# One layer of a hybrid decoder trunk: head 0's weights loaded beside x, own keys and values waited for at their first use, up to seven probability tiles, and a planner with new costs and due times

## The chip, the cores and the metric

The kernel runs as one program on all 8 cores of one Trainium2 chip. Each core has a TensorE (PE), a VectorE (DVE), a ScalarE (ACT), a GpSimd (POOL) and a SyncE (SP), and each engine runs its own list of instructions in the order in which the program wrote it. The metric is the device time of the slowest core, in microseconds (us). Cores 2b and 2b+1 share batch b. Every core computes all keys, values and recurrence steps of its sequence, and every second block of 128 queries.

## The reference, cut to what matters

```python
h    = rmsnorm(x, norm_mix_g)                     # x: 4 x 4096 x 1024, float32
q, k, v, lru_u, lru_g = split(h @ w_in)           # 3 x 512 columns of attention, 2 x 512 of the LRU
# differential attention: 4 heads, two softmax maps (m = 0, 1) of 64 dims each, causal, ALiBi
p    = softmax(q0 k0^T + bias) - lam * softmax(q1 k1^T + bias)
attn = rmsnorm(p @ v, subln_g) * (1 - lambda_init)
# RG-LRU: conv of width 4, two gates from 8 blocks of 64 x 64, linear recurrence over time
u    = conv4(lru_u); r = sigmoid(u @ w_rg); i = sigmoid(u @ w_ig)
a    = exp(8 r log_sigmoid(L)); hs = scan(a, sqrt(1 - a^2) * i * u)
x    = x + concat(attn, hs * gelu(lru_g)) @ w_out
x    = x + relu(rmsnorm(x, norm_mlp_g) @ w_up)^2 @ w_down        # 4096 hidden
y    = rmsnorm(x, final_g)
```

## The kernel before, in words

All work is transposed: features lie on partitions, time runs along the free axis. The kernel has a mixed stage (norm of x, projections, attention, recurrence, output projection of three of four blocks of own tokens) and an MLP stage behind it. The change touches the mixed stage alone.

**x.** x comes in 8 chunks of 512 tokens, each in four transfers of 512 KB (`sp_x`). For chunk c, ACT squares each quarter (`act_sq`, L920, the item "sq"), PE sums the squares over features with a matrix of ones in two halves of four matmuls (`pe_ones`, L772, "ones"), ACT makes the reciprocal root (L927, L930, "rt"), and DVE writes the normed chunk into hT in four pieces (`dve_h`, L1145, "h"). There are four staging slots; chunks 4 to 7 wait for a slot's earlier chunk to be normed.

**Attention.** Piece n = 4 head + I, with I = 0 to 3, is the block of 512 own queries against 1024 (I+1) keys. The projections of n are k (two groups g of 512 keys, `pe_k`, L693), v (two groups, `pe_v`, L719) and q (L705); DVE moves them out of PSUM (L1154 and L1155 "kev", L1172 "vev", L1164 "qev"). `STEPS` lists all (n, map m, key block kb) steps: 16, 32, 48 and 64 steps for I = 0 to 3, 640 in all; `NSTART[n]` is the first step of n. A step is a score matmul "S" (L662, on the diagonal L664 as well) and up to four "PV" matmuls (L678). Two steps make a pair, which has one Exp on ACT (`act_exp`, L913). The scores of a pair lie in one of two PSUM tiles, the probabilities in one of three SBUF tiles `pt`. So S of pair p waits for Exp of pair p-2, and Exp of pair p waits for PV of pair p-3. In the kernel before, the first S of n waits for all keys of n, and the first PV for all values of n, own ones too. After the last pair come the sums of squares (L1122), the power -1/2 on POOL (`pool_rstd`, L609), the scaling (L1132, "attb"), a transpose on PE (L762, "attT") and its copy (L1138).

**Recurrence.** Eight rounds r of four channel groups: projection u (L732), its copy (L1188), conv (L941, L1200, L1205), gates gr and gi (L741), tanh and exp on ACT, one window per round with the square root (L976) between two table loads, scans on DVE (L1224, L1229), and the gelu gate g (L752).

**Weights.** They come as float32 pieces through three staging tiles `wst`: SP issues the piece (`sp_weights`, L509), POOL scales it by the norm's gain and casts it (`pool_weights`; L596 for q, k, v, L593 for u and g, L589 for the gates), and SP waits (L496) for the cast of three pieces before. Head 0's eight pieces are the first of this list. In SP's order they stand between the chunks: three of them behind chunk 0, five behind chunk 1, then the small position rows (`sp_aug`) and chunks 2 to 7, with `sp_aug(2)`, which waits for the scores of n = 0, between chunks 5 and 6.

**Start.** PE runs 40 matmuls of 256 columns (L860) once the constants `cbf` have landed. POOL, ACT and DVE then meet at a semaphore `start`, for which PE, ACT and DVE wait before their lists begin. POOL's list is: head 0's casts, the gates' casts, rstd(0), rstd(1), casts of u, rstd(2), casts of g, and so on.

**Planner.** `plan()` is a list scheduler, run when the program is built. It knows a cost for each item (`COST`), a transfer time `X_US` for a quarter of a chunk, needs, and a due step (`aim`), and it writes the order of PE, ACT and DVE. It takes the earliest engine that can work and picks by `rank`; items due more than `AHEAD` steps later aren't taken. It also deals out the two PSUM banks that all projections, sums, gates and transposes share. The orders are fixed in the program: if an instruction waits longer on the chip than in the plan, all behind it on its engine wait too.

## Time and profile before

| what | value |
|---|---|
| time, median of 3 runs | 1213.78 us (1213.19 to 1215.53) |
| profiled execution | 1214.76 us, span of its slowest core 1213.7 us |
| spans of the 8 cores | 1207.1 to 1213.7 us |
| busy PE, DVE, ACT, POOL | 1084.5, 692.9, 595.2, 152.8 us |
| mean granted TensorE clock, slowest core | 0.957 |
| idle time of ACT's Exp until PE's PV | 81.1 us |

Engines are listed by busy time and as tenths in 40 slices of the span (about 30 us each); PEclk is the share of full speed that TensorE was granted. A row of the timeline has a start, a busy time, the engine, the line, what is written from what, a count, and in brackets the idle time in front of it with what ended it.

### The profile page before, as it was taken

How to read it: one execution, taken by the hardware profiler on the slowest of the kernel's cores; microseconds unless marked ns; L12 is line 12 of the kernel's file. 1: busy time of each engine (PE TensorE's matmuls, PEld its weight loads, DVE VectorE, ACT ScalarE, POOL GpSimd, SP SyncE). 2: the span in 40 equal slices, each digit the busy share in tenths (PEclk: the TensorE clock that was granted, in tenths of full speed). 3: DMA queues.
4: the chain of work that ended last, by engine and by line, in shares of the span. 5: the costliest groups of instructions: out<-in, count | busy, mean ns of one | idle time of the engine just before them, and what ended most of it. 6: DMA issues, size and time to landing. Idle time of an engine off the chain costs nothing.

```text
span 1213.7 us, 22855 instructions; the slowest of 8 cores (1207.1 to 1213.7 us)
## 1 busy us (share of the span) xinstructions
PE 1084.5 (89%) x7464; PEld 603.0 (50%) x7464; DVE 692.9 (57%) x1371; ACT 595.2 (49%) x766; POOL 152.8 (13%) x220
## 2 busy tenths in 40 slices
PE   3778989898889789797899998999999999999994
PEld 1345646565556456565665543444444444444442
DVE  2575477778778887877843444543334344333456
ACT  3475777578797667887655642310230032013332
POOL 2000240000020000200031001520311032011000
PEclk7798989999899999999999989999999999999998
DMA  7951230000010000100048201640422052121016
GB/s 201 275 150 38 72 97 2 3 13 10 2 35 2 2 22 2 35 1 3 2 140 276 100 1 36 190 122 1 130 79 70 4 160 85 32 75 39 1 70 208
DMA packets 45953, 84.47 MB, mean 70 GB/s; under 512 B 4112, under 2 KB 8592, under 8 KB 45840
## 3 DMA queue, kind: packets, MB, share of 16 engines
q1 hardware_dynamic: 45840, 83.01, 22.2%
q8 instruction: 65, 1.06, 0.4%
q14 instruction: 48, 0.39, 0.1%
HBM read 74.61 MB, written 8.39 MB: 68 GB/s over the span
## 4 chain that ended last, share of the span: by engine, by line
PE 69%; DVE 14%; issue 6%; ACT 4%; DMA 4%; POOL 1%; SPq 1%; DVEq 1%; ACTq 0%; POOLq 0%
PE PS L842 18%; PE P L897 17%; PE P L678 6%; PE PS L662 6%; PE P L787 4%; PE P L693 4%; PE P L732 3%; PE P L719 3%; DVE area_l L1200 2%; DMA wst<-wqkv 2%; ACT pt L913 2%; PE P L752 2%; DVE hT L1324 2%; PE P L705 1%; DVE area_l L1229 1%
## 5 line engine op out<-in xcount | busy, mean ns | idle before, releaser
L913 ACT ACTIVATE pt<-PS 128x1024 bf16<-128x1024 f32 (+1 forms) x320 | 276.6, 893 | 134.3 <-PE P L678 81.1
L1043 ACT ACTIVATE QT<-PS 128x512 f32<-128x512 f32 x128 | 76.3, 597 | 310.2 <-PE PS L842 303.2
L662 PE MATMUL PS<-QT,KT 68*128 68x512 bf16 (+3 forms) x640 | 170.7, 354 | 30.6 <-ACT pt L913 28.9
L678 PE MATMUL P<-Vr,pt 128*128 128x129 bf16 x2176 | 174.0, 224 | 6.7 <-DVE att L1112 2.8
L678 PEld LDWEIGHTS P<-Vr,pt 128*128 128x128 bf16 x2176 | 146.1, 99 | 49.7 <-issue 13.6
L1370 DVE TENSOR_TENSOR hT<-P,hT 128x512 f32<-128x512 f32 x128 | 88.0, 691 | 120.3 <-PE P L897 120.3
L897 PE MATMUL P<-attn_mixT,Vr 128*128 128x512 bf16 x512 | 131.4, 379 | 1.9 <-DVE hT L1370 1.9
L897 PE MATMUL P<-lru_mixT,area_w 128*128 128x512 bf16 x512 | 131.4, 379 | 0.0
L842 PE MATMUL PS<-area_l,area_w 128*128 128x512 bf16 x512 | 111.2, 379 | 0.0
L662 PEld LDWEIGHTS PS<-QT,KT 68*128 68x128 bf16 x640 | 53.4, 99 | 76.7 <-issue 47.9
L609 POOL TENSOR_TENSOR sm<-sm,mhalf 128x4 f32<-128x4 f32 x16 | 18.0, 1126 | 520.5 <-DVE sm L1126 520.5
L1317 DVE SCALAR_TENSOR_TENSOR lru_mixT<-PS,QT 128x512 bf16<-128x512 f32 x64 | 44.3, 692 | 66.2 <-ACT QT L1043 66.2
L897 PEld LDWEIGHTS P<-attn_mixT,Vr 128*128 128x128 bf16 x512 | 50.0, 98 | 62.7 <-issue 2.8
L1317 DVE SCALAR_TENSOR_TENSOR attn_mixT<-PS,QT 128x512 bf16<-128x512 f32 x64 | 44.0, 691 | 64.3 <-ACT QT L1043 64.3
L897 PEld LDWEIGHTS P<-lru_mixT,area_w 128*128 128x128 bf16 x512 | 50.1, 98 | 60.4
L842 PEld LDWEIGHTS PS<-area_l,area_w 128*128 128x128 bf16 x512 | 50.0, 98 | 60.5
L693 PE MATMUL P<-hT,wqk_b 128*128 128x512 bf16 x256 | 67.9, 406 | 12.4 <-POOL wqk_b L596 7.4
L1200 DVE SCALAR_TENSOR_TENSOR area_l<-area_l,pv 128x512 f32<-128x512 f32 x96 | 73.3, 764 | 7.9 <-ACT area_l L941 1.1
L719 PE MATMUL P<-wqk_b,hT 128*128 128x128 bf16 x1024 | 67.0, 226 | 5.6 <-DVE KT L1155 4.1
L719 PEld LDWEIGHTS P<-wqk_b,hT 128*128 128x128 bf16 x1024 | 62.7, 101 | 12.5 <-issue 9.7
L842 PE MATMUL PS<-area_l,KT 128*128 128x512 bf16 x256 | 67.4, 387 | 1.2 <-DVE attn_mixT L1317 1.1
L732 PE MATMUL P<-hT,area_w 128*128 128x512 bf16 x256 | 64.9, 392 | 3.0 <-DVE Vr L1172 1.3
(113 smaller groups left out, 1375.2 us busy)
## 6 DMA issues: line engine op xcount, KB each, us to landing
wst<-wup SPq DMA_DIRECT2D x64, 256.0 KB, 3.2
wst<-wdn SPq DMA_DIRECT2D x64, 256.0 KB, 3.2
area_l<-xf SPq DMA_DIRECT2D x20, 512.0 KB, 12.1
hT<-xo SPq DMA_DIRECT2D x4, 2048.0 KB, 14.2
yT<-hT SPq DMA_DIRECT2D x16, 512.0 KB, 3.3
wst<-wqkv SPq DMA_DIRECT2D x32, 192.0 KB, 2.4
lru_mixT<-xf SPq DMA_DIRECT2D x8, 512.0 KB, 8.5
wst<-wout SPq DMA_DIRECT2D x16, 256.0 KB, 3.5
```

The source lines that it names most:

```text
L662: i = e.matmul(out[:, col0:512], lhsT=kT, rhs=QT[0:68, n % 2, m, col0:512], start=True, stop=not diag)
L678: i = e.matmul(PO[qi // 2][:, qi % 2, :], lhsT=pt[G // 2 % 3][:, G % 2, qi * 128:(qi + 1) * 128], rhs=Vr[:, piece % NRING, kb % 8, :], sta ...
L693: i = e.matmul(fill(("k", n, g))[:], lhsT=wqk_b[:, c, 128:256], rhs=hT[:, c, t0:t0 + 512], start=(c == 0), stop=(c == 7))
L719: i = e.matmul(fill(("v", n, g))[:, b * 128:(b + 1) * 128], lhsT=hT[:, c, t0:t0 + 128], rhs=wqk_b[:, c, 256:384], start=(c == 0), stop=(c ...
L732: ins = e.matmul(fill(("u", i))[:], lhsT=wu_b[:, c, cg * 128:(cg + 1) * 128], rhs=hT[:, c, r * 512:(r + 1) * 512], start=(c == 0), stop=(c ...
L842: i = e.matmul(P[ui % 4][:], lhsT=wup_of(s, c)[:, j * 128:(j + 1) * 128], rhs=hmT[:, c, tt * 512:(tt + 1) * 512], start=(c == 0), stop=(c ...
L897: i = e.matmul(P[4 + di % 4][:], lhsT=wdn_g[j // 4][:, j % 4, fc * 128:(fc + 1) * 128], rhs=actT[j // 4][:, j % 4, tt * 512:(tt + 1) * 512 ...
L913: e.activation(out=pt[p % 3][:, :, col0:512], in_=PS[p % 2][:, :, col0:512], func=AF.Exp).then_inc(S["exp"], 1)
L1043: e.activation(out=sqm[ui % 2], in_=P[ui % 4][:], func=AF.Square).then_inc(S["upsq"], 1)
L1200: e.scalar_tensor_tensor(out=uc[cg], in0=b[:, 1 + k:513 + k], scalar=pcol(PC_CW + cg * 4 + k), in1=uc[cg], op0=ALU.mult, op1=ALU.add).then ...
L1317: e.scalar_tensor_tensor(out=actT[s][:, j, tt * 512:(tt + 1) * 512], in0=P[ui % 4][:], scalar=0.0, in1=sqm[ui % 2], op0=ALU.is_gt, op1=ALU ...
L1370: e.tensor_tensor(out=x1T[:, fc, tsl], in0=P[4 + di % 4][:], in1=x1T[:, fc, tsl], op=ALU.add).then_inc(S["x2add"], 1)
```

## The change

Six things are done together. (1) Head 0's q, k, v weights leave the list of pieces: they come as two transfers into the unused part of attn_mixT, right behind chunk 0; DVE casts channels 0 to 3, POOL channels 4 to 7, ahead of their lists. Chunks 1 to 5 then follow on SP with no wait on a cast. (2) POOL does rstd(0) and rstd(1) ahead of the gates' casts. (3) The meeting at `start` goes; each engine waits for what it uses. The warming matmuls read the ones, not `cbf`, and half of them use 64 rows. (4) S and PV wait for own keys and values at kb = 8I and 8I+4, the first steps that use them, and the projections' due steps move accordingly. (5) Probabilities have 7 places in heads 0 and 1, 5 in head 2 and 3 in head 3, in parts of attn_mixT that are not yet written. (6) The planner's costs, leads, ranks and limits change, so PE's, ACT's and DVE's orders change all through the mixed stage.

```diff
+def places():
+    last, out = [None] * 7, []
+    for p in range(NG // 2):
+        h = STEPS[2 * p][0] // 4
+        s = min(range(3 if h == 3 else 5 if h == 2 else 7), key=lambda i: -1 if last[i] is None else last[i])
+        out.append((s, last[s]))
+        last[s] = p
+    return out
...
-X_US = 2.4
-AHEAD = 16
-LRU_STEPS = 48
+X_US = 1.9
+EARLY = {"ones": 4, "gi": 16, "onesE": -2, "g": 2, "attT": 8, "k": -2, "o": -8, "v": -2, "gr": 16, "u": 2, "q": -2}
+AHEAD = 109
+LRU_STEPS = 51
+LRU_FIRST = 84
...
-    lead = [-30, -30, -20, -8, 8, 20, 40, 56]
+    lead = [-60, -95, -34, -14, -32, -30, 2, 52]
...
-        lo = NSTART[n - 1] + (12 if I == 0 else 0) if n else -30
-        hi = NSTART[n] - 6 if n else -20
+        if I == 0:
+            lo, hi = (NSTART[n - 1] + 36, NSTART[n] - 6) if n else (-36, -20)
+        else:
+            lo, hi = NSTART[n - 1] + 8 * I - 2, NSTART[n] + 8 * I - 4
...
-        add(("S", G), ([("kev", n, 0), ("kev", n, 1), ("qev", n)] if first else [])
-            + [("exp", G // 2 - 2) if G >= 4 else None], G - 2, (512 - col0) / 2370 + (0.07 if diag else 0.0), "PE")
+        piece = (kb - 8 * I) // 4 if m == 0 and kb >= 8 * I and kb % 4 == 0 else None
+        add(("S", G), [("qev", n) if first else None, ("kev", n, piece) if piece is not None else None,
+                       ("exp", G // 2 - 2) if G >= 4 else None], G - 2,
+            0.015 + (512 - col0) / 2370 + (0.07 if diag else 0.0), "PE")
...
         if eng[item] == "ACT":
             if name == "exp":
                 return (1, 0)
-            return (0, aim[item]) if 2 * len(seen["exp"]) - len(seen["PV"]) >= 2 else (2, aim[item])
+            early = 2 * len(seen["exp"]) - len(seen["PV"]) >= 1 and len(seen["S"]) - 2 * len(seen["exp"]) < 4
+            return (0 if early else 2, aim[item])
         if eng[item] == "DVE":
-            first = {"po": 0, "ubcopy": 1, "kev": 1, "vev": 1, "qev": 1, "attTev": 1, "oadd": 1, "conv": 2}
+            first = {"po": 0, "ubcopy": 2, "kev": 0, "vev": 0, "qev": 0, "attTev": 0, "conv": 4,
+                     "iiu": 4, "scan": 4, "ssq": 1, "h": 1, "gate": 2, "garg": 0}
...
         def sp_program(e):
-            e.dma_start(out=cb_sb[:], in_=cbf[:, :]).then_inc(S["constb"], 16)
+            sp_x(e, 0, (0, 1))
             e.dma_start(out=pv[:], in_=pvec[:, :]).then_inc(S["const"], 16)
             e.dma_start(out=lam_sb, in_=lamv.rearrange("p (a d) -> p a d", d=64)).then_inc(S["const"], 16)
-            sp_x(e, 0)
-            sp_weights(e, 0, 2)
+            sp_x(e, 0, (2, 3))
+            for half in range(2):
+                e.dma_start(out=w0[:, 4 * half:4 * half + 4, :],
+                            in_=wqkv_v[0, :, 4 * half:4 * half + 4, :]).then_inc(S_w0[half], 16)
             sp_x(e, 1)
-            sp_weights(e, 3, 7)
+            e.dma_start(out=cb_sb[:], in_=cbf[:, :]).then_inc(S["constb"], 16)
             sp_aug(e, 0)
+            sp_aug(e, 1)
             sp_x(e, 2)
             sp_x(e, 3)
-            sp_aug(e, 1)
...
-            pool_weights(e, *pieces_of("wqk", 0))
-            pool_weights(e, *pieces_of("wgate"))
+            pool_wqk0(e)
             pool_rstd(e, 0)
             pool_rstd(e, 1)
+            pool_weights(e, *pieces_of("wgate"))
             pool_weights(e, *pieces_of("wu"))
...
             if m == 0 and kb == 0:
-                e.wait_ge(S["kev"], 2 * (n + 1))
                 e.wait_ge(S["qev"], n + 1)
                 e.wait_ge(S_aug[n % 2], 32 * (n // 2 + 1))
+            if m == 0 and kb in (8 * I, 8 * I + 4):
+                e.wait_ge(S["kev"], 2 * n + 1 + (kb - 8 * I) // 4)
...
+            for k in range(WARM // 4):
+                for half in range(2):
+                    rows = slice(64 * half, 64 * half + 64)
+                    e.matmul(P[6 + half][:, 0:256], lhsT=ones_bf[rows, :], rhs=two[rows], start=True, stop=True)
+                for half in range(2):
+                    e.matmul(P[6][:, 0:256], lhsT=ones_bf[:], rhs=two, start=True, stop=True)
...
-            if p >= 3:
-                e.wait_ge(S["pv"], 2 * p - 4)
-            e.activation(out=pt[p % 3][:, :, col0:512], in_=PS[p % 2][:, :, col0:512],
+            place, before = PLACE[p]
+            if before is not None:
+                e.wait_ge(S["pv"], 2 * before + 2)
+            e.activation(out=pt[place][:, :, col0:512], in_=PS[p % 2][:, :, col0:512],
```

## Rows read from the trace of the kernel before

**Rows 1.** The page's first two parts: busy share, and tenths in 40 slices.

```profile
PE 1084.5 (89%) x7464; PEld 603.0 (50%) x7464; DVE 692.9 (57%) x1371; ACT 595.2 (49%) x766; POOL 152.8 (13%) x220
...
PE   3778989898889789797899998999999999999994
...
PEclk7798989999899999999999989999999999999998
DMA  7951230000010000100048201640422052121016
```

**Rows 2.** Busy time by stage: stretch, its us, PE, PEld, DVE, ACT, POOL, granted clock, DMA.

```profile
0.00:140.00 140.00, 96.98 (x790) 59.40 (x791) 73.33 (x132) 73.87 (x90) 17.32 (x30) 0.83 0.54 159
140.00:640.00 500.00, 439.58 (x3955) 288.81 (x3954) 370.81 (x854) 370.14 (x463) 49.03 (x60) 0.96 0.08 24
640.00:720.00 80.00, 75.63 (x559) 42.61 (x556) 32.29 (x64) 45.88 (x54) 6.48 (x9) 0.99 0.41 133
720.00:1214.00 494.00, 472.30 (x2166) 212.22 (x2166) 216.51 (x322) 105.32 (x161) 79.92 (x121) 0.98 0.26 80
```

**Rows 3.** The same view, stretches of 20 us in the first 160 us.

```profile
20.00:40.00 20.00, 10.11 (x52) 4.16 (x52) 8.32 (x9) 8.20 (x10) 5.14 (x5) 0.59 0.70 190
40.00:60.00 20.00, 13.94 (x70) 7.26 (x71) 11.45 (x13) 9.27 (x11) 0.00 (x0) 0.74 0.93 295
60.00:80.00 20.00, 18.71 (x173) 12.00 (x172) 18.36 (x37) 16.12 (x22) 0.00 (x0) 1.00 0.24 60
80.00:100.00 20.00, 7.53 (x72) 5.27 (x71) 8.45 (x15) 7.22 (x8) 2.21 (x3) 0.69 0.70 228
...
140.00:160.00 20.00, 18.65 (x175) 11.99 (x174) 9.10 (x30) 16.97 (x19) 3.99 (x4) 1.00 0.07 17
```

**Rows 4.** The timeline of the first 60 us: warming, casts of head 0, chunk 2.

```profile
3.10 5.80 PE L860 MATMUL P<-cb_sb,ones_bf 128*128 128x256 bf16 x40 [3.10 <-DMA cb_sb<-cbf]
...
24.21 3.97 POOL L596 TENSOR_SCALAR wqk_b<-wst,pv 128x384 bf16<-128x384 f32 x3 [4.94 <-DMA wst<-wqkv]
28.67 0.58 POOL L596 TENSOR_SCALAR wqk_b<-wst,pv 128x384 bf16<-128x384 f32 x1 [0.49 <-DMA wst<-wqkv]
28.80 2.80 SPq L479 DMA_DIRECT2D lru_mixT<-xf  x4
...
31.07 3.57 PE L693 MATMUL P<-hT,wqk_b 128*128 128x512 bf16 x8 [5.98 <-POOL wqk_b L596]
...
34.48 1.06 ACT L920 ACTIVATE hT<-lru_mixT 128x1024 bf16<-128x1024 f32 x1 [9.52 <-DMA lru_mixT<-xf]
...
37.96 1.23 DVE L1145 TENSOR_TENSOR hT<-area_l,rt 128x1024 bf16<-128x1024 f32 x1 [1.83 <-ACT rt L930]
...
59.57 0.60 PE L662 MATMUL PS<-QT,KT 68*128 68x512 bf16 x2
```

**Rows 5.** The timeline from 73 to 130 us: chunk 6, rstd(0), the transpose, chunk 7.

```profile
73.98 4.06 SPq L479 DMA_DIRECT2D lru_mixT<-xf  x4
...
92.65 1.25 POOL L589 CAST wgate_b<-wst 128x512 bf16<-128x512 f32 x2 [61.73 <-DMA wst<-wgate]
93.87 1.02 POOL L609 TENSOR_TENSOR sm<-sm,mhalf 128x4 f32<-128x4 f32 x1
...
96.29 0.58 PE L762 MATMUL P<-cb_sb,attb 128*128 128x128 bf16 x4 [10.12 <-DVE attb L1132]
...
129.37 1.21 DVE L1145 TENSOR_TENSOR hT<-area_l,rt 128x1024 bf16<-128x1024 f32 x1
```

**Rows 6.** Waits of PE from 200 to 640 us: total, times, longest.

```profile
PE PS L662 <- ACT pt L913: 19.7, 32, 1.6
```

**Rows 7.** Groups of ACT from 160 to 640 us, with what ended the idle time.

```profile
L913 ACT ACTIVATE pt<-PS 128x1024 bf16<-128x1024 f32 (+1 forms) x230 | 199.1, 893 | 72.9 <-PE P L678 41.9 <-PE PS L662 19.7 <-PE PS L664 10.7
```

**Rows 8.** POOL's timeline: rstd of n = 3 and of n = 15.

```profile
221.01 1.35 POOL L609 TENSOR_TENSOR sm<-sm,mhalf 128x4 f32<-128x4 f32 x1 [45.13 <-DVE sm L1126]
...
723.27 1.02 POOL L609 TENSOR_TENSOR sm<-sm,mhalf 128x4 f32<-128x4 f32 x1 [53.12 <-DVE sm L1126]
```

More of the change, by code:

```diff
@@ L62, in weight_pieces @@
 def weight_pieces():
-    out = [("wqk", 0, c, 384) for c in range(8)] + [("wgate", c, 0, 512) for c in range(2)]
+    out = [("wgate", c, 0, 512) for c in range(2)]
     out += [("wu", c, 0, 512) for c in range(8)] + [("wg", c, 0, 512) for c in range(8)]
@@ L128, in plan @@
         for q in range(4):
-            add(("x", c, q), [("h", before, 3)] if before is not None else [], lead[c], X_US, "DMA")
+            add(("x", c, q), [("h", before, 3)] if before is not None else [], c - 50, X_US, "DMA")
             add(("sq", c, q), [("x", c, q)], lead[c])
+            if c == 0 and q == 1:
+                add(("consts",), [("x", 0, 1)], lead[0])
+        if c == 0:
+            for half in range(2):
+                add(("w0", half), [("x", 0, 3)], -49.9, 2.8, "DMA")
+            add(("cast0", 0), [("w0", 0)], -39, 2.0, "DVE")
+            add(("cast", 0), [("w0", 1)], -39, 3.4, "POOL")
         add(("ones", c, 0), [("sq", c, 1)], lead[c] + 1)
@@ L231, in plan @@
     done, order = {}, {"PE": [], "ACT": [], "DVE": [], "DMA": [], "POOL": []}
-    clock = dict.fromkeys(order, 0.0)
+    clock = dict.fromkeys(order, 1.0)
+    clock["DMA"] = 2.2
     todo = {e: {} for e in order}
@@ L265, in rank @@
                 return (1, 0 if name == "S" else 1)
[L266 to L268 removed]
+            return (0, due) if due <= EARLY.get(name, 0) else (2, due)
         if eng[item] == "ACT":
@@ L307, in plan @@
         users[b].append(u)
+    order["DVE"].remove(("cast0", 0))
     return order, bank_of
@@ L352, in build_program @@
         S_y = es.enter_context(nc.semaphore("d_y"))
+        S_w0 = [es.enter_context(nc.semaphore(f"d_w0_{i}")) for i in range(2)]
         def sb(name, shape, dt):
@@ L477, in sp_x @@
                 e.wait_ge(S["h"], 4 * (before + 1))
-            for q in range(4):
+            for q in parts:
                 e.dma_start(out=xst[s][:, 2 * q:2 * q + 2, :],
@@ L609, in pool_rstd, with pool_wqk0 @@
             e.tensor_tensor(out=sm[:, 12:16], in0=sm[:, 12:16], in1=mhalf[:], op=ALU.pow).then_inc(S["rstd"], 1)
+        def pool_wqk0(e):
+            e.wait_ge(S["const"], 32)
+            e.wait_ge(S_w0[1], 16)
+            for c in range(4, 8):
+                i = e.tensor_scalar(out=wqk_b[:, c, :], in0=w0[:, c, :], scalar1=pcol(PC_GMIX + c), scalar2=1.0,
+                                    op0=ALU.mult, op1=ALU.mult)
+            i.then_inc(S["wqk0p"], 1)
         def pool_program(e):
@@ L681, in pe_pv, with pe_wqk @@
             i.then_inc(S["pv"], 1)
+        def pe_wqk(e, n, halves):
+            h = n // 4
+            if h > 0:
+                e.wait_ge(S["wcast"], pieces_of("wqk", h)[1] + 1)
+            else:
+                for half in halves:
+                    e.wait_ge(S["wqk0p" if half else "wqk0d"], 1)
         def pe_k(e, n, g, part):
@@ L1341, in dve_program @@
             e.wait_ge(S["dvec"], 4)
-            e.drain().then_inc(S["start"], 1)
-            e.wait_ge(S["start"], 3)
+            e.wait_ge(S_w0[0], 16)
+            for c in range(4):
+                i = e.tensor_scalar(out=wqk_b[:, c, :], in0=w0[:, c, :], scalar1=pcol(PC_GMIX + c), scalar2=None,
+                                    op0=ALU.mult)
+            i.then_inc(S["wqk0d"], 1)
             dve_work(e)
```

115 lines of the change are left out of this document (61 added, 54 removed).

## The prediction

> **What bounds the kernel now.** I read the page first, then busy time by stage, then the first 160 us finely, and last who waits for whom. The page says that PE is busy for 89% of the span and the others for 57% or less [rows 1]; no other engine can be the bound of the whole. The slices show where PE isn't full: the first five, three of them at a lower clock too, and single dents later. From 720 us on (the MLP) PE is busy for 472.3 of 494 us at a clock of 0.98 [rows 2]. That part isn't touched, and I carry it over as it is.
>
> What is to be won lies ahead of it. As a measure I take for each stretch its length less PE's busy time times the granted clock: the time in which PE did no full-speed work. From 0 to 140 us that is 140 - 97.0 x 0.83 = 59.5 us; from 140 to 640 us it is 500 - 439.6 x 0.96 = 78 us, 16% of the stretch; from 640 to 720 us 5 us [rows 2]. PE's list is fixed and its work is the same after the change, but for the warming. So a microsecond that is saved in this measure, wherever in the first 640, should come off the end, as long as PE stays the engine with the most work.
>
> **The start, 59.5 us lost now.** Four things make it, and I read them in order of time.
>
> First, the projections start late. The first k matmul runs at 31.07 us, and what released it is POOL's cast of head 0's weights, with 5.98 us of idle time charged to it [rows 4]. PE's list is fixed, so the sums of chunk 1, which stood behind that k, waited too: chunk 1 was normed from 37.96 us on [rows 4].
>
> Second, SP stood between the pieces of head 0. It waits for a cast before it issues the next piece, and chunk 2 was issued at 28.80 us only. Its first quarter arrived for ACT at 34.48 us after 9.52 us of idle time [rows 4]. In 20 to 40 us the DMA engines moved 190 GB/s, in the next 20 us 295 GB/s [rows 3].
>
> Third, chunk 6 was issued at 73.98 us [rows 5], because SP had to pass sp_aug(2), which waits for the scores of n = 0, and those began at 59.57 us [rows 4]. The DMA engines were busy for only 0.24 of 60 to 80 us [rows 3].
>
> Fourth, POOL's list held the gates' casts ahead of rstd(0). The gates' pieces landed behind chunk 7, so the cast ran at 92.65 us, rstd(0) at 93.87 us, and PE, in whose list the transpose of n = 0 was due, sat idle for 10.12 us [rows 5]. PE was busy for 7.5 of 20 us there, at a clock of 0.69 [rows 3].
>
> The change answers all four. Bytes up to the end of chunk 1 are 2 x 2.1 MB of x, 1.6 MB of weights and 0.2 MB of constants: 6.0 MB. At 275 GB/s (between the 228 to 295 GB/s of the loaded stretches [rows 3]) and 2 us until the first bytes, they are in by 24 us, about as before. The weights, 3.9 MB into the stream, are in by 16 us. POOL's casts took 0.58 us alone and 3.97 / 3 = 1.32 us each in the time of DVE's norm [rows 4]; four of them are 2.3 to 5.3 us. DVE's four casts aren't in this trace; a DVE pass over 1024 columns took 1.23 us [rows 4], so for 384 I take 0.5 us each, 2 us, bounded by 0.5 and 5 us for all. They sit ahead of DVE's whole list, so the norm of chunk 0 waits for them, to about 15 us, and is half done by 18 us. The first k then runs at 19 us, 12 us earlier, and chunk 1 is normed by 32 us, some 10 us earlier. Scores of n = 0 follow the q of this chunk: 36 us, against 59.57. By then sp_aug(2) has its scores (45 us) before SP comes to it, so the stream isn't cut. x and head 0's weights are 18.6 MB: 70 us at 275 GB/s, 65 at 295 and 84 at 228. Before, the last of x had landed just before 92.65 us, and its norm ended at 130.6 us [rows 5].
>
> The Trainium skill ("SBUF — State Buffer", section "Who interferes with whom") says that the pair is an exclusive lock: GpSimd blocks wholly while VectorE runs an instruction in a two-port mode, which tensor_scalar may enter, or one with two SBUF inputs. The slow POOL casts beside DVE's two-input norm, 1.32 against 0.58 us, agree for the second kind; for the first, this trace has no row. By that rule POOL's four casts would queue behind DVE's four and then behind the norm of chunk 0, and the first v and the second half of k would come up to 5 us later than 19 us.
>
> Now the sum. To 19 us PE does the warming (5.80 us of busy time [rows 4], 4.8 by this measure) and the sums of chunk 0, 8 matmuls (1.7 us at full clock): 12.5 us lost. From 19 to 90 us norms, projections of head 0 and attention of n = 0 to 2 are to be done. Work for PE is there, but DVE and ACT have nearly as much as it: each of DVE's 32 norm pieces costs 1.23 us and each of ACT's 32 squares 1.06 us [rows 4], on top of the evictions and Exps. The rows give two ends: 60 to 80 us, where x was there, lost 6%, and 20 to 60 us lost 40 - 10.1 x 0.59 - 13.9 x 0.74 = 23.7 us, 59% [rows 3]. I take 30%, nearer to the first as the stream isn't cut: 21.3 us. From 90 to 140 us I take the 6.8% of 140 to 160 us [rows 3]: 3.4 us. Together 37.2 against 59.5: **22 us gained**, with 39 and 1.5 us at the two ends. The warming's half-row form and its earlier start I cost at nothing: it ended at 8.9 us, and nothing for PE to do is there before chunk 0's squares. If it left the clock lower, the loss is the half of what runs until the clock is back, under 3 us.
>
> **The attention stage, 78 us lost now.** Up to seven places take away Exp's wait for PV. In 160 to 640 us ACT was idle for 72.9 us ahead of Exp, 41.9 of it ended by PV [rows 7]. That alone is worth nothing, as ACT isn't the bound. It is worth something where a late Exp then holds PE: PE waited for Exp ahead of S for 19.7 us, 32 times, at most 1.6 us [rows 6]. The share 41.9 / 72.9 = 57% of it goes: 11 us. The rest stays, as the scores still have two PSUM tiles, so S of p waits for Exp of p-2 however many places there are. The clock, 0.96 on 440 us, costs 17.6 us in this stretch; fewer gaps return perhaps 2 of them. Against it stand new waits: at 24 places (12 pieces with I > 0, two groups) S and PV now come close behind their own keys and values. Such a wait lies between 0 and the 1.6 us of the longest wait for Exp; with the planner placing them I take 0.1 us, 2.4 us together, and 38 us if all were at the top. What the new costs, dues and ranks do to the order can't be read off this trace; I put it at 0, from -10 to +15 us. Sum: 11 + 2 - 2 = **about 10 us gained**, range -12 to +30. The switch to the next head has less time now (its cast may start at step 36 instead of 12 of the piece before), but eight casts at 0.58 to 1.32 us are 5 to 11 us [rows 4], and the 28 steps left are 29 us, at (723.27 - 221.01) / 480 = 1.05 us a step [rows 8]; that stays hidden.
>
> **The forecast.** 1214.76 - 22 - 10 = 1182.8 us for a profiled execution; the median before is 1 us under its profiled one, so 1182 us.
>
> **Rivals.** *Only the start pays.* Two PSUM tiles of scores hold PE as before, and the stock of probabilities stays unused. For: PE's waits for Exp are at most 1.6 us long, a sign of the double buffer rather than of stalls behind PV. Against: 41.9 us of Exp's idle time did end on PV. 1214 - 22 = 1192 us. *The planner's clock now fits.* The order wastes much less in the attention stage: start 28, stage 26 us, 1160 us. For: 16% is lost there with no other engine above 75%, and a plan with wrong costs makes such gaps. Against: 19.7 us of it are all that a single cause holds. *ACT's new rank holds Exp* (slower). ACT now takes its other work ahead of Exp as soon as one step of probabilities is in stock, and work due up to 109 steps later may be drawn in. There are 230 pairs from 160 to 640 us [rows 7], and each Exp that comes late by d holds PE's next S by d. At 0.15 us each that is 34.5 us lost; less the 22 of the start the kernel is 12 us slower, 1226 us. It decides from 22 / 230 = 0.1 us per pair. For: Exp is 199.1 us of ACT's 370.1 us of work [rows 2, 7], so the work that may step ahead of it is nearly as much. Against: PE now has PVs in stock to run meanwhile. *The transfers don't keep up* (the change doesn't do what it says): 8 cores load at once, the stream runs at the 228 GB/s of 80 to 100 us [rows 3], and ACT's fixed list stands before a quarter that isn't there. x is in at 84 instead of 70 us, the start gains 8 us less; with the stage's 10 it is 1190 us. It falls within the second case.
>
> **How the numbers follow.** Forecast 50%, only the start or late transfers 29%, the planner fits 12%, Exp held 9%. The forecast's own range is 1170 to 1189. To leave no more than 20% out I go from 1158, for the third case, to 1205, where the start gives 9 us and the stage nothing. Faster by over 0.2% (2.4 us, about what a measurement of this kernel can tell from no change) 91%; within it 2%; slower 7%, nearly all the fourth case.
>
> **What would show it.** The first k (L693) near 19 us and the first S (L662) near 36 us; chunk 7's last norm by 95 us; no wait of 10 us at L762; the 20 us stretches from 20 to 80 us at a clock of 0.9 and over; rstd(3) on POOL 25 us before the 221.01 us of now and rstd(15) 32 us before 723.27 [rows 8]; Exp's idle time behind PV under a quarter of 41.9 us in heads 0 to 2; S's waits for Exp near 9 us. I am wrong if PE's loss from 140 to 640 us grows, or if the first 90 us still lose over half of their time.

## The result and the profile after

The changed kernel took 1148.93 us (median of 4 runs, 1147.91 to 1152.17) against 1214.24 us before: a ratio of 0.9466, 95% interval 0.9444 to 0.9489. It is 65 us faster, where 32 were forecast, and the time lies below the stated range (1158 to 1205). Single executions of any kernel here can fall into a slower state of the chip; ratios leave these out and medians don't, which lifts those of a_3places, a_ownkv and s_best by 1.3, 1.4 and 0.5 us, and for a_costs and s_planonly, where it would lift them by more, the time given is the ratio times the time before.

The page after, its first two parts, to be read beside [rows 1]:

```profile
span 1146.9 us, 22975 instructions; the slowest of 8 cores (1141.3 to 1146.9 us)
...
PE 1059.8 (92%) x7464; PEld 590.2 (51%) x7464; DVE 690.7 (60%) x1375; ACT 592.0 (52%) x766; POOL 156.5 (14%) x216
...
PE   4889979999998999989999989999999999999993
...
PEclk7989999999999999999999999999999999999998
DMA  8861130000100000100548006502420332040036
```

PE has the same 7464 instructions in 25 us less busy time, at a mean granted clock of 0.980 instead of 0.957: fewer of them run at the lower clock. Busy time by stage follows, cut where the same work ends (the power for n = 15, which closes the attention, runs at 657.79 us instead of 723.27), to be read beside [rows 2]; columns as there.

```profile
0.00:140.00 140.00, 112.54 (x909) 65.71 (x910) 86.03 (x161) 95.26 (x118) 16.61 (x26) 0.90 0.56 159
140.00:575.00 435.00, 400.96 (x3803) 268.55 (x3801) 352.61 (x825) 347.35 (x438) 49.91 (x60) 0.99 0.09 26
575.00:655.00 80.00, 78.49 (x594) 44.89 (x592) 34.93 (x68) 41.30 (x48) 8.63 (x9) 1.00 0.46 142
655.00:1147.00 492.00, 467.85 (x2166) 211.09 (x2164) 217.18 (x324) 108.05 (x164) 81.33 (x121) 0.99 0.27 80
```

By the prediction's measure (length less busy time times clock) the first 140 us lose 140 - 112.5 x 0.90 = 38.7 us, against 59.5. The stage behind it loses 435 - 401.0 x 0.99 = 38 us, against 78. So 21 of the 65 us stand in the first stretch and 40 in the second; the last two hold 3.5 and 2. Some 14 of the 40 are clock: at 0.96 it cost 17.6 us there, at 0.99 it costs 4.0. The rest is PE's waiting: all its waits in that stretch add up to 58 us before (80 waits) and 32 us after (57). The marks of the two stages on POOL's timeline, beside [rows 8]:

```profile
84.18 1.90 POOL L653 TENSOR_TENSOR sm<-sm,mhalf 128x4 f32<-128x4 f32 x1 [56.61 <-DVE sm L1200]
...
203.67 1.02 POOL L653 TENSOR_TENSOR sm<-sm,mhalf 128x4 f32<-128x4 f32 x1 [37.46 <-DVE sm L1200]
...
657.79 1.02 POOL L653 TENSOR_TENSOR sm<-sm,mhalf 128x4 f32<-128x4 f32 x1 [31.86 <-DVE sm L1200]
```

n = 3 is 17 us earlier than before, n = 15 is 65 us earlier: heads 1 to 3 took 454 us instead of 502. The timeline of the start, beside [rows 4] and [rows 5]:

```profile
7.55 9.01 SPq L521 DMA_DIRECT2D area_l<-xf  x4
...
18.01 1.86 PE L838 MATMUL P<-hT,ones_bf 128*128 128x512 bf16 x4 [6.96 <-ACT hT L999]
...
19.20 1.41 DVE L1419 TENSOR_SCALAR wqk_b<-attn_mixT,pv 128x384 bf16<-128x384 f32 x4 [7.48 <-DMA attn_mixT<-wqkv]
...
21.28 6.29 POOL L660 TENSOR_SCALAR wqk_b<-attn_mixT,pv 128x384 bf16<-128x384 f32 x4 [19.67 <-DMA attn_mixT<-wqkv]
21.48 5.16 DVE L1219 TENSOR_TENSOR hT<-area_l,rt 128x1024 bf16<-128x1024 f32 x4 [0.87 <-ACT rt L1009]
...
24.33 1.87 PE L759 MATMUL P<-hT,wqk_b 128*128 128x512 bf16 x4 [4.45 <-DVE hT L1219]
...
49.80 0.60 PE L715 MATMUL PS<-QT,KT 68*128 68x512 bf16 x2
...
65.10 1.91 SPq L521 DMA_DIRECT2D lru_mixT<-xf  x4
...
69.69 1.06 ACT L999 ACTIVATE hT<-lru_mixT 128x1024 bf16<-128x1024 f32 x1 [5.77 <-DMA lru_mixT<-xf]
...
71.16 1.01 PE L715 MATMUL PS<-QT,KT 68*128 68x512 bf16 x2 [4.11 <-ACT pt L983]
```

In the kernel before, the rows of chunk 0's last square and of its norm were

```profile
16.31 1.06 ACT L920 ACTIVATE hT<-area_l 128x1024 bf16<-128x1024 f32 x1 [1.67 <-DMA area_l<-xf]
...
22.23 4.94 DVE L1145 TENSOR_TENSOR hT<-area_l,rt 128x1024 bf16<-128x1024 f32 x4 [13.98 <-ACT rt L930]
```

and the last square of this chunk in the changed one

```profile
16.81 1.06 ACT L999 ACTIVATE hT<-area_l 128x1024 bf16<-128x1024 f32 x1 [1.77 <-DMA area_l<-xf]
```

The first k comes at 24.33 us (forecast 19, before 31.07), the first scores at 49.80 us (forecast 36, before 59.57), and chunk 6 is still issued late, at 65.10 us, since SP still passes the position rows of piece 2 first. The squares of that chunk keep ACT waiting, the Exp stands behind them in its list, and PE behind the Exp.

Groups of ACT from 160 to 575 us, beside [rows 7]: the two rows of Exp are the three old places and the four in attn_mixT.

```profile
L983 ACT ACTIVATE pt<-PS 128x1024 bf16<-128x1024 f32 (+3 forms) x136 | 118.6, 893 | 35.1 <-PE PS L715 14.4 <-PE PS L719 13.2 <-PE P L735 6.9
L983 ACT ACTIVATE attn_mixT<-PS 128x1024 bf16<-128x1024 f32 (+3 forms) x90 | 78.9, 891 | 14.5 <-PE PS L715 8.1 <-PE PS L719 3.9 <-PE P L735 2.0
```

Exp's idle time behind PV fell from 41.9 to 8.9 us. What PE waited for from 140 to 575 us, beside [rows 6]:

```profile
PE P L798 <- DVE area_l L1262: 3.8, 3, 1.4
PE PS L715 <- ACT attn_mixT L983: 3.7, 7, 1.7
PE P L785 <- DVE KT L1229: 3.6, 2, 2.6
PE PS L715 <- ACT pt L983: 3.6, 10, 0.7
```

S waited for Exp 7.3 us, against 19.7 from 200 to 640 us before (24.0 from 140 to 640 us). Behind that one row, the view of [rows 6] goes on with

```profile
PE P L762 <- DVE attb L1132: 2.5, 1, 2.5
PE P L719 <- DVE KT L1155: 2.4, 3, 1.6
```

and smaller ones: before the change, too, most of what PE waited for was in small pieces.

### The profile page after: what moved, and what is told of

It is laid out like the page before. It is cut to its first block, busy times and chain, and to the rows that moved or that the text cites. A ratio compares the mean times of both kernels' runs of the same rounds, so it can differ in the third digit from the quotient of the medians.

```text
span 1146.9 us, 22975 instructions; the slowest of 8 cores (1141.3 to 1146.9 us)
## 1 busy us (share of the span) xinstructions
PE 1059.8 (92%) x7464; PEld 590.2 (51%) x7464; DVE 690.7 (60%) x1375; ACT 592.0 (52%) x766; POOL 156.5 (14%) x216
## 4 chain that ended last, share of the span: by engine, by line
PE 68%; DVE 16%; issue 6%; DMA 4%; ACT 2%; POOL 1%; DVEq 1%; SPq 1%; ACTq 0%; POOLq 0%
PE PS L908 18%; PE P L966 18%; PE PS L715 6%; PE P L735 6%; PE P L853 4%; PE P L785 4%; PE P L798 3%; PE P L759 3%; DVE area_l L1274 3%; DVE area_l L1303 2%; PE P L772 2%; DVE hT L1398 2%; DMA attn_mixT<-wqkv 1%; PE P L818 1%; DVE area_l L1298 1%
## 5 line engine op out<-in xcount | busy, mean ns | idle before, releaser
L983 ACT ACTIVATE pt<-PS 128x1024 bf16<-128x1024 f32 (+2 forms) x197 | 171.4, 893 | 55.2 <-PE P L735 20.7
L715 PE MATMUL PS<-QT,KT 68*128 68x512 bf16 (+3 forms) x640 | 166.9, 348 | 12.1 <-ACT pt L983 8.2
L983 ACT ACTIVATE attn_mixT<-PS 128x1024 bf16<-128x1024 f32 (+3 forms) x123 | 108.6, 898 | 17.8 <-PE PS L715 9.5
L735 PE MATMUL P<-Vr,pt 128*128 128x129 bf16 x1336 | 104.4, 220 | 1.8 <-DVE att L1183 1.0
L735 PEld LDWEIGHTS P<-Vr,pt 128*128 128x128 bf16 x1336 | 87.0, 97 | 25.5 <-issue 3.3
L785 PE MATMUL P<-wqk_b,hT 128*128 128x128 bf16 x1024 | 67.0, 224 | 6.6 <-DVE KT L1229 3.6
L785 PEld LDWEIGHTS P<-wqk_b,hT 128*128 128x128 bf16 x1024 | 61.9, 101 | 13.2 <-issue 11.1
L735 PE MATMUL P<-Vr,attn_mixT 128*128 128x129 bf16 x840 | 67.4, 220 | 0.4 <-DVE att L1186 0.4
```

Of the source, the lines that this page charges most:

```text
L715: i = e.matmul(out[:, col0:512], lhsT=kT, rhs=QT[0:68, n % 2, m, col0:512], start=True, stop=not diag)
L735: i = e.matmul(PO[qi // 2][:, qi % 2, :], lhsT=pt[PLACE[G // 2][0]][:, G % 2, qi * 128:(qi + 1) * 128], rhs=Vr[:, piece % NRING, kb % 8, : ...
L785: i = e.matmul(fill(("v", n, g))[:, b * 128:(b + 1) * 128], lhsT=hT[:, c, t0:t0 + 128], rhs=wqk_b[:, c, 256:384], start=(c == 0), stop=(c ...
L983: e.activation(out=pt[place][:, :, col0:512], in_=PS[p % 2][:, :, col0:512], func=AF.Exp).then_inc(S["exp"], 1)
```

## The experiments

A plan has an end of its own: the time at which the planner's own clock places the last item of PE's list. It is arithmetic on `COST` that the program does when it is built, and it leaves out the MLP. I give it beside each time: in all kernels with the changed start the measured time was 500 to 518 us above it, and 522 to 528 us in three with the old one (516 in b_rstd). A difference of less than some 10 us isn't told by it. Each kernel was timed on one chip together with the kernel before; the brackets behind a time give the ratio to it and the 95% interval of the ratio.

### Leaving out one part of the change

**a_3places**: three places in every head.

```diff
-        s = min(range(3 if h == 3 else 5 if h == 2 else 7), key=...)
+        s = min(range(3), key=...)
```

> The changed kernel with three places for probabilities in every head, as in the kernel before; the planner runs anew with this limit. If the places gave most of the 40 us that the attention stage gained beyond the start, the time rises from 1149 to 1170-1190 us and ACT's idle time ahead of Exp behind PV returns to about 40 us. If they gave the 11 us that I forecast for them, it is about 1160. If they gave nothing because the planner and the later waits did it, it stays within 3 us of 1149.

Measured 1168.58 us (0.9623, 0.9601 to 0.9645): 20 us more.

**a_ownkv**: own keys and values waited for at a piece's first step, with projections due as before.

```diff
-            if m == 0 and kb in (8 * I, 8 * I + 4):
-                e.wait_ge(S["kev"], 2 * n + 1 + (kb - 8 * I) // 4)
+            if m == 0 and kb == 0:
+                e.wait_ge(S["kev"], 2 * (n + 1))
...
-            lo, hi = NSTART[n - 1] + 8 * I - 2, NSTART[n] + 8 * I - 4
+            lo, hi = NSTART[n - 1], NSTART[n] - 6
```

> The changed kernel with all keys of a piece waited for ahead of its first score and all values ahead of its first PV, in the plan and in the program, and the five projections of a piece due over the steps of the piece before, as in the kernel before. If waiting at the first use is what fills PE, the time rises to 1160-1175 us and PE's waits on L1229 and L1246 grow to over 10 us. By my forecast the late waits cost about 2 us, so this would be 1147 us; a third theory, that it matters at the change of heads alone, gives 1152-1156.

Measured 1186.96 us (0.9774, 0.9751 to 0.9796): 38 us more, above all that was expected.

**a_oldplan**: the planner's old costs, ranks and limits.

```diff
-AHEAD = 109
-LRU_STEPS = 51
-LRU_FIRST = 84
+AHEAD = 16
+LRU_STEPS = 48
+LRU_FIRST = NSTART[3] + 4
...
-            return (0, due) if due <= EARLY.get(name, 0) else (2, due)
+            return (0, due) if due <= 0 else (2, due)
```

> The changed kernel with the planner's costs, transfer time, ranks of PE, ACT and DVE, the limit of 16 steps ahead, and the due steps of the recurrence as before; places, late waits and the start stay as changed. If the planner's new view is what filled the stage, the time rises to 1170-1190 us. By my forecast it is worth nothing, -10 to +15 us: 1139 to 1164 us, taken as 1149.

Measured 1209.33 us (0.9966, 0.9951 to 0.9982): 60 us more, again above what was expected.

**a_startonly**: all three of these together.

> All three undone together (three places, keys and values waited for at a piece's first step, the planner's old costs and ranks): what is left is the changed start alone, with the new due steps of the norms. By my forecast the start is worth 22 us, so 1192 us. If the parts of the stage add, this rise over 1149 is the sum of the other three rises; if they need each other it is more than the sum; if one does the work of another, less.

Measured 1200.03 us (0.9889, 0.9863 to 0.9915). The three rises are 20, 38 and 60 us, 118 together; undoing all three costs 51. And under the old ranks and costs the kernel with both freedoms (1209) is slower than the one without (1200). So these rises can't be the parts' worth. Something else is lost each time that one part is taken out. POOL's power of n = 3 runs at 200.60 us here, 20 us earlier than before, and that of n = 15 at 707.96 us, 15 us earlier: what the start gained in head 0 is partly lost again in heads 1 to 3.

### What is lost each time

**a_planonly**: changed start and changed planner, without the two freedoms.

> The changed start and the changed planner (costs, ranks, limits), but three places and all keys and values waited for at a piece's first step: neither of the two freedoms. Beside the kernel with the changed start alone, at 1200 us, it gives what the planner's new view is worth by itself. If the planner is only good with the freedoms, 1195-1205 us; if its worth doesn't hang on them, about 1200 - 40 = 1160-1175. With both freedoms but the old view the time was 1209 us, so I take 1195.

Measured 1187.72 us (0.9799, 0.9781 to 0.9817), 12 us under a_startonly. That lies between the two cases of the expectation and below the 1195 us taken.

**a_costs**: old costs and old transfer time in the changed kernel.

```diff
-X_US = 1.9
+X_US = 2.4
...
-        add(("PV", G), [...], G, 0.04 + (512 - col0) / 128 * 0.058, "PE")
+        add(("PV", G), [...], G, (512 - col0) / 128 * 0.075, "PE")
```

> The changed kernel with the planner's old costs and old transfer time; ranks, limits and due steps as changed. If the 60 us between the new and the old view come from costs that fit the chip, 1175 us or more. If the ranks and limits do it, within 8 us of 1149. No cost moved by more than 23% but PV's (0.30 to 0.27 us) and the conv, scan and gate ones by 5 to 10%, so I take 1157.

Measured 0.9689 (0.9668 to 0.9709) of 1212.2, 1174.5 us: 26 us more.

**a_actrank2**: ACT's old rank from step 96 on.

```diff
+            if len(seen["S"]) >= 96:
+                early = 2 * len(seen["exp"]) - len(seen["PV"]) >= 2
             return (0 if early else 2, aim[item])
```

> The changed kernel with ACT's old rank from step 96 on: other work goes ahead of Exp once two steps of probabilities are in stock, whatever the stock of scores, where the changed one wants one step and fewer than four steps of scores waiting. If this rank is what feeds PE, 1160-1180 us, with more waits of S for Exp. The rival that the rank costs time (Exp held) gives less than 1149. I take 1155.

Measured 1164.27 us (0.9602, 0.9587 to 0.9618): 15 us more.

**a_lag**: the planner's assumed delay between engines. No instruction changes but in its place in the order.

```diff
-LAG = 0.25
+LAG = 0.28
```

> The changed kernel with one number of the planner moved that means nothing for the work: the lag between engines 0.28 instead of 0.25 us. It shows how far the time scatters when the order is merely another one of the same kind. If the plans are robust, within 3 us of 1149; if the changed constants were searched for on the chip and the order is a lucky one, 1155-1175 us.

Measured 1172.45 us (0.9669, 0.9647 to 0.9692): 23 us more, for nothing. This run decides how the others are to be read. The changed constants sit in a narrow dip, and an edit to the plan can leave it whether it means something or not. Not every edit does: by the plan's end alone, which needs no chip, a lag of 0.24, 0.26 and 0.27 us gives 643, 647 and 657 us, against 641 at 0.25 and 658 at 0.28, and an `AHEAD` of 100 changes nothing. The rises of 20 us without the extra places, of 15 us with the old rank and of 26 with the old costs are about as large as that of a_lag, so by themselves they price nothing.

The plan's end tells most of it before the chip does:

```
kernel        plan's end   measured   difference
a_startonly     697.9       1200.0      502
a_oldplan       696.3       1209.3      513
a_planonly      679.2       1187.7      509
a_ownkv         672.6       1187.0      514
a_costs         662.3       1174.5      512
a_3places       659.8       1168.6      509
a_lag           658.4       1172.5      514
a_actrank2      651.8       1164.3      513
changed         641.3       1148.9      508
```

### Each part beside equally well searched constants

To price a part fairly, both sides need constants that are equally good for them. I searched them for each case by the plan's end alone, starting from the changed ones: `EARLY`, `AHEAD`, the recurrence's steps, and the due steps of the norms and the projections, some 7800 sets for s_planonly and about as many for the others. In s_planonly, for instance:

```diff
-EARLY = {"ones": 4, "gi": 16, "onesE": -2, "g": 2, "attT": 8, "k": -2, "o": -8, "v": -2, "gr": 16, "u": 2, "q": -2}
-AHEAD = 109
+EARLY = {"ones": 38, "gi": 22, "onesE": 28, "g": 34, "attT": 72, "k": -2, "o": -10, "v": 12, "gr": -4, "u": 4, "q": 6}
+AHEAD = 87
...
```

**s_planonly**: without the two freedoms.

> Three places and keys and values waited for at a piece's first step, as the kernel that took 1187.7 us, but the planner's due steps, limits and head starts searched anew for this case: some 7800 sets tried by the end of the plan alone, which falls from 679 to 652 us. In the runs so far the time was the plan's end plus 508 to 514 us. If the plan's end tells the time, 1160-1167 us, and most of what the stage gained is the search for constants. If the search only fits the planner's model, 1175-1190.

Measured 0.9597 (0.9566 to 0.9628) of 1212.47, 1163.6 us; plan's end 652.4.

**s_3places**: late waits, three places.

> Three places, late waits for own keys and values, constants searched as long as in the other searched kernels: the plan ends at 647 us, against 660 us with the changed kernel's constants. By the plan's end 1155-1161 us. Then four more places are worth 6 to 9 us between orders that are equally well searched, and not the 20 us that leaving them out of the changed kernel cost. If the places act beyond the plan, 1165 or more.

Measured 1156.61 us (0.9537, 0.9517 to 0.9557); plan's end 646.8. It is 8 us over the changed kernel (6 over s_best, the changed kernel searched further), not 20.

**s_ownkv**: all places, early waits.

> Seven, five and three places, keys and values waited for at a piece's first step, constants searched as long: the plan ends at 647 us, against 673 us with the changed kernel's constants. By the plan's end 1155-1161 us, so late waits are worth 6 to 9 us and not 38. If late waits matter beyond what the plan sees, 1170 or more.

Measured 1165.29 us (0.9610, 0.9594 to 0.9625); plan's end 647.2. That is 7 us over what the plan's end gives, and 16 over the changed kernel; it equals the kernel without either freedom. As measured, late waits gave 7 us beside three places (1163.6 to 1156.6) and 16 beside seven, and the extra places nothing unless own keys may come late. These are differences between single searched orders. Two searched orders of one and the same kernel, v_aug2 and v_aug2s below, lie 6 us apart, so a part of 6 to 9 us isn't clear of that; the 13 to 15 us that both freedoms give together (1163.6 against 1150.4 and 1148.9) are.

**s_best**: the changed kernel, searched further.

> The changed kernel with its constants searched further in the same way: the plan ends at 638 us instead of 641. By the plan's end 1146-1150 us, against 1149 of the changed kernel. If the changed constants were chosen by times on the chip and not by the plan, this is slower, 1152-1160.

Measured 1150.44 us (0.9485, 0.9464 to 0.9506); plan's end 638.2. No gain: three microseconds of the plan's end are below what it can tell.

**b_sold**: the kernel before, nothing but constants searched, with its own costs.

```diff
-AHEAD = 16
-LRU_STEPS = 48
+AHEAD = 19
+LRU_STEPS = 50
+LRU_FIRST = 100
+EARLY = {"ones": -6, "gi": -4, "onesE": -20, "g": 2, "attT": 2, "k": 0, "o": -12, "v": -2, "gr": -2, "u": 0, "q": 10}
...
-            return (0, due) if due <= 0 else (2, due)
+            return (0, due) if due <= EARLY.get(name, 0) else (2, due)
```

> The kernel before with nothing but its planner's constants searched (head starts per kind of work, limit ahead, due steps), by the plan's end, with its own old costs: 665 us instead of 686. Everything that runs is as before: the start, three places, early waits. If constants alone carry over, 1214 - 21 = 1193 us, range 1187-1200. If the search pays only on top of costs that fit the chip, 1205-1214.

Measured 1187.14 us (0.978, 0.9759 to 0.9802): 27 us faster than the kernel before, with the same instructions in another order; plan's end 665.2. The waits of its PE, whole span, begin with

```profile
PE PS L662 <- ACT pt L913: 16.5, 27, 1.9
PE P L772 <- ACT hT L920: 13.5, 4, 5.5
PE P L762 <- DVE attb L1132: 11.8, 5, 7.9
PE P L693 <- POOL wqk_b L596: 8.7, 2, 6.2
```

S waits 16.5 us for Exp with three places and the old waits, 28.9 us in the kernel before. The stalls of the start are all still there. POOL's power of n = 3 runs at 219.28 us, 2 us earlier than before, and that of n = 15 at 697.47 us, 26 us earlier: the gain stands in heads 1 to 3.

**b_snew**: the same under the changed costs, the ones set from measured times.

> The kernel before with its constants searched in the same way but under the changed costs (the ones set from measured times): plan's end 663 us instead of 682 with the same costs unsearched. If the costs matter for what a search finds, it beats the kernel searched under the old costs by 5 us or more: 1183-1188. If they don't, both are 1193 within 4 us.

Measured 1186.86 us (0.9781, 0.9763 to 0.98): the same, at a plan's end of 662.9. What fitted costs add to a search isn't to be seen here, so the 26 us of a_costs need no other reason than the dip. Its S waits

```profile
PE PS L662 <- ACT pt L913: 26.0, 33, 1.9
```

for Exp, 9.5 us more than in b_sold, in the same time. This wait doesn't tell how good an order is.

### Places at run time, and the start

**a_3plan7run**: the order of a_3places on every engine, the places of the changed kernel at run time (`places()` without an argument gives 7, 7, 5 and 3).

```diff
+PLACE = places((3, 3, 3, 3))
 ORDER, BANK_OF = plan()
+PLACE = places()
```

> The order of the kernel with three places (1168.6 us), instruction for instruction on every engine, but at run time the probabilities have the seven, five and three places. Only waits of Exp for PV become laxer. If places act as a cushion at run time, 1160 or less. If they act through the order that the planner can then write, 1166-1169, and Exp's idle time behind PV falls while the kernel's time doesn't.

Measured 1168.07 us (0.9625, 0.9609 to 0.964), against 1167.3 for a_3places (1168.58 less the 1.3 us named above). ACT's waits over the whole span, first of a_3places and then of this kernel:

```profile
ACT pt L983 <- PE P L735: 49.2, 34, 4.9
```

```profile
ACT pt L984 <- PE P L736: 16.8, 12, 4.2
ACT attn_mixT L984 <- PE P L736: 0.5, 1, 0.5
```

Exp waits 32 us less for PV, and the kernel is no faster. In this order a laxer wait alone is worth nothing: the next scores come when PE's list has them. What the places give, they give through the orders that they allow.

**b_rstd**: the kernel before, one edit in POOL's list.

```diff
-            pool_weights(e, *pieces_of("wgate"))
             pool_rstd(e, 0)
             pool_rstd(e, 1)
+            pool_weights(e, *pieces_of("wgate"))
```

> The kernel before with one edit: on POOL rstd(0) and rstd(1) run ahead of the gates' two casts. PE's wait of 10.1 us at the transpose of n = 0 goes. If it comes off the end in full, 1204 us. The rival: with the list of PE as it was, the gates' casts now wait behind rstd(1), and chunk 7 was on its way until 92 us anyway, so that half or less is kept: 1208-1212.

Measured 1202.05 us (0.9909, 0.9888 to 0.993): 12 us, somewhat more than the stall itself. Its timeline and its stretch from 80 to 100 us, beside [rows 3] and [rows 5]:

```profile
78.26 1.02 POOL L609 TENSOR_TENSOR sm<-sm,mhalf 128x4 f32<-128x4 f32 x1 [47.00 <-DVE sm L1126]
...
85.62 0.48 PE L762 MATMUL P<-cb_sb,attb 128*128 128x128 bf16 x4
...
80.00:100.00 20.00, 15.42 (x136) 9.97 (x134) 12.13 (x21) 10.89 (x14) 0.00 (x0) 0.91 0.54 167
```

PE is busy for 15.4 us of these 20 at a clock of 0.91, where it was 7.5 us at 0.69. The gain beyond the 10.1 us is in line with that: the matmuls behind the stall ran at the lower clock before. Of the 14 us of a_startonly, 2 would be left for the weights' transfers, the free issue of chunks 1 to 5 and the missing meeting. That subtraction isn't clean: b_rstd keeps PE's order and a_startonly doesn't. At POOL's power of n = 3, b_rstd is 12 us earlier than before (208.57 us) and a_startonly 20 (200.60 us), and a_startonly loses 5 us of this behind it.

**v_aug2**: the changed kernel with the position rows of piece 2 behind chunks 6 and 7 on SP.

```diff
-            sp_aug(e, 2)
             sp_x(e, 6)
             sp_x(e, 7)
+            sp_aug(e, 2)
```

> The changed kernel with one line of SP's list moved: the position rows of piece 2 go behind chunks 6 and 7, so that the scores of n = 0 no longer hold the issue of chunk 6. Chunk 6 was issued at 65.10 us, 15 us later than its slot was free, ACT waited 5.8 us for it with Exps behind, and PE 7.0 and 4.1 us behind ACT. Chunk 6 should be issued near 50 us and these waits go: 1149 - 8 = 1141 us, range 1137-1146. If the planner's order has DVE or ACT full there anyway, or if a later norm takes over, 1147-1149.

Measured 1141.37 us (5 runs, 1141.16 to 1144.2; 0.9413, 0.9397 to 0.943): 7.6 us under the changed kernel (6.4 by the two ratios) and the fastest of all. Chunk 6 is issued at 50.66 us, and from 60 to 80 us PE is busy for 19.1 us:

```profile
50.66 1.91 SPq L521 DMA_DIRECT2D lru_mixT<-xf  x4
68.84 1.94 SPq L521 DMA_DIRECT2D area_l<-xf  x4
70.88 0.54 SPq L531 DMA_DIRECT2D KT<-kaug  x1
...
60.00:80.00 20.00, 19.06 (x188) 12.83 (x189) 19.18 (x36) 18.13 (x23) 1.89 (x1) 1.00 0.53 147
```

In the changed kernel the same stretch reads

```profile
60.00:80.00 20.00, 15.60 (x109) 9.20 (x108) 13.31 (x23) 12.36 (x16) 0.00 (x0) 0.83 0.67 174
```

That is 19.1 - 15.6 x 0.83 = 6.1 us of full-speed work more, about the gain. The order of every compute engine is the same in both. One thing in my expectation was misread: the 7 us wait of PE on the squares is the one at 18.01 us, for chunk 0, and it stayed (6.2 us); the 4.1 us wait on Exp went.

**v_aug2s**: the same move with the constants of s_best.

> The same move in the kernel with the constants searched further (1150.4 us, plan's end 638 instead of 641 us). That kernel has the same wait for chunk 6, 6.3 us. If the move is worth the same in both, about 1142 us, and then the two are one within their scatter; if the search's 3 us had been hidden behind that wait, 1138.

Measured 1147.33 us (0.9461, 0.9445 to 0.9478), 3 us under s_best. The search's lower plan's end wasn't hidden behind the wait; it isn't there on the chip. Why the same move gives 6 to 8 us in one order and 3 in the other isn't shown. Of these two searched orders of one kernel the one with the earlier plan's end (638 against 641 us) is 6 us slower.

## Why the prediction was wrong

**The failed step** is the term for the planner: "What the new costs, dues and ranks do to the order can't be read off this trace; I put it at 0, from -10 to +15 us." In its place the runs showed a gain of 36 us, more than twice the 15 that I allowed; the search for constants alone gives 27 on the kernel before. As a chain from the kernel before to the changed one, with searched constants from the second step on:

```
before                                         1214
changed start, old constants (a_startonly)     1200    -14
constants searched for it (s_planonly)         1164    -36
late own keys and values (s_3places)           1157     -7
more places (changed kernel)                   1149     -8
```

POOL's powers of n = 3 and n = 15 (in us, slowest core of one profiled execution of each kernel) say where these gains stand:

```
kernel          n = 3    n = 15   heads 1 to 3
before          221.0     723.3       502
b_sold          219.3     697.5       478
b_rstd          208.6     710.0       501
a_startonly     200.6     708.0       507
s_planonly      203.4     674.8       471
s_3places       210.5     667.3       457
changed         203.7     657.8       454
```

The 36 us include the new ranks and costs as well as the searched constants, as s_planonly has all three. All of them stand in heads 1 to 3 (507 to 471 us). b_sold and b_snew give 27 us for the constants alone on the kernel before, whichever costs; beside the changed start, the search takes a_planonly from 1188 to 1164 us with costs and ranks as they are. What is left may be the ranks, or that the search had more to move with a better start. That stays open. The profile did hold the size of what was there to win, 78 us lost in the stage, and the third case, "the planner's clock now fits", named it. I gave it 12% because the largest single cause I could name was 19.7 us. It was the wrong argument: a poor fixed order doesn't show as one large wait but as many small ones. That case's mechanism, costs that fit, isn't what the runs show either: the search gave the same 27 us with either set of costs. The clock's term was too small with it: "fewer gaps return perhaps 2" of 17.6 us, and about 14 came back.

**The places.** Forecast 11 us in the stage, measured 6 to 8 beside late waits, none beside early ones. That the size is near is luck, and the way was wrong. By the table, 7 us of the difference between s_3places and the changed kernel are there by n = 3 and 3 us come in heads 1 to 3, where I had nearly all of the 11. I took the share of Exp's waits that ends on PV as what PE would be given back. a_3plan7run takes 32 of the 49 us of a_3places away in the same order, and nothing comes back. The signs that I had named, Exp's idle time behind PV under a quarter (8.9 of 41.9 us) and S's waits near 9 us (7.3), both came true without showing the step right; b_snew has S wait 9.5 us longer than b_sold in the same time.

**The late waits.** Forecast a loss of 2.4 us as new waits, measured a gain of 7 to 16 us. The step counted only the waits that come and left out the freedom for the planner to lay projections under the first steps of a piece: in heads 1 to 3 s_3places is 15 us shorter than s_planonly, though it reaches n = 3 7 us later. Nor did the new waits come: no S waits for keys and no PV for values among PE's waits. The 3.6 us of L785 behind L1229 are a projection of v, which waits for a PSUM bank until DVE has copied keys out of it.

**The start.** Forecast 22 us. By the measure the first 140 us of the changed kernel gained 20.8, but the changed start alone (a_startonly) gained 14 at the end. Up to n = 3 it had gained 20, near the forecast, and heads 1 to 3 took 5 us longer. So the premise that a microsecond saved anywhere in the first 640 us comes off the end didn't hold once the order was planned anew. The POOL edit alone gives 12 (b_rstd): the fourth of the four causes was right in its place and its size.

The first cause was wrong in what follows once the casts are out of the way. I let the norm of chunk 0 run from 15 us and the first k at 19 us. The first k came at 24.33 us, released by that norm, which began at 21.48 us behind the reciprocal root, 0.75 us earlier than before. The root waited for the sums, these for the squares, and the last quarter of chunk 0 was squared at 16.81 us, against 16.31 us before. At the 275 GB/s and the 2 us of the sum, the 2.1 MB of chunk 0 would have been in by 10 us. That the weights landed at 19.20 us and not at 16 cost nothing here: DVE's four casts were done at 20.61 us, ahead of the root. Chunk 1 came late too: its last quarter was squared at 29.69 us and its norm began at 36.73 us, against 37.96 before, where I had it normed by 32. The third cause was wrong: I had the scores of n = 0 at 36 to 45 us, before SP came to sp_aug(2). They came at 49.80 us and later, and the stream was cut again; v_aug2 prices this at 6 to 8 us. The last norm ended at 101 us instead of the 95 forecast.

By the lock that the Trainium skill describes ("SBUF — State Buffer", section "Who interferes with whom"), whichever of POOL's cast and DVE's norm piece with its two SBUF inputs begins first holds the shared ports until it ends, and the other waits. Rows agree in kind: four casts from 21.28 us took 6.29 us beside four norm pieces from 21.48 us, or 1.57 us each, outside the 0.58 to 1.32 us of [rows 4]; and a wait of 1.53 us for these casts stood in PE's list ahead of the second half of the first k. The 5 us given for this rule would have put this half near 24 us. It came at 27.72 us, but only these 1.53 us of it are the casts'; the rest is the norm, late for x.

**The slower case**, Exp held behind ACT's other work, didn't show: with the old rank (a_actrank2) the kernel is 15 us slower, not faster. How much of that is the rank and how much the dip wasn't separated.

## What to carry to other kernels

Where a program's order comes from a planner with free constants, its constants are a part of the kernel like any other: search them by the plan's end, and price every other edit only between versions that are searched equally, since an edit that means nothing moved this kernel by 23 us. Between two equally searched orders, 6 us can still be chance. A wait that is loosened at run time can give nothing if the engine that should profit keeps its order (32 us of Exp's waits gone, nothing gained). And a wait that the planner doesn't know of, here of a DMA queue for scores or of POOL for gate weights, is worth looking for first: two such moves gave 12 us in the kernel before and 7.6 us in the changed one, though the second gave only 3 us in another order.

## What the runs showed of the hardware

POOL's cast of 128x384 float32 took 0.58 us alone, 1.32 us beside DVE's norm before and 1.57 us beside it after; DVE's own casts of the same shape took 1.41 / 4 = 0.35 us. The 40 warming matmuls, half of them on 64 rows, took 8.4 us (1.48 to 9.9) instead of 5.8. The first half of chunk 0 was there for ACT at 6.75 and 8.82 us, the second at 13.98 and 16.81 us, though the core moved 228 GB/s in those 20 us, at which 2.1 MB take 9 us. Before, with other transfers issued behind chunk 0, the last two quarters were squared at 13.59 and 16.31 us. That later transfers of the queue share the engines with earlier ones, so that an early one in a full queue still lands late, is my reading of these times; no run varied it alone.
